# Paired heads in attention, earlier first rows on ScalarE, and 16 expert rows moved from TensorE to VectorE

## Chip, cores and metric

The kernel runs on one core of a Trainium2 chip. The metric is the device time of one execution in microseconds (us). Engines: TensorE (PE; its weight loads are listed apart as PEld), VectorE (DVE), ScalarE (ACT), GpSimd (POOL), SyncE (SP), and 16 DMA engines.

## What is computed

A two-layer encoder over 512 tokens of width 1024, all in float32. Cut to what matters:

```python
for l in range(DEPTH):                              # 2 layers
    z = rms_norm(x, g_mix[l]) @ w_in[l]             # split among four head groups, 4 heads x 64 each
    o_a = mixer_window(...)    # window of +-128 keys, learned sink, 2 key/value heads
    o_b = mixer_axial(...)     # normalised q and k, dense, 2 key/value heads
    o_c = mixer_dilated(...)   # gathered by stride, here as dense scores plus a mask, 2 key/value heads
    o_d = mixer_mla(...)       # low-rank latents, 64+32 wide keys per head, dense
    x = x + concat(rms_norm of each group) @ w_out[l]
    x = x + peer_ffn(rms_norm(x, g_ffn[l]), ...)    # 16384 one-neuron experts, 8 heads, top 16 each
return rms_norm(x, g_final)
```

In groups A, B and C query heads 0 and 1 share key/value head 0, and heads 2 and 3 share head 1. In `peer_ffn` every token picks 8 x 16 = 128 experts; for each one it needs the dot product of the token with the expert's row u, a Gelu, a gate, and adds weight x row v to the token's output. A row u and its row v lie together in one table, 2 x 1024 floats.

## The kernel before

The program is written by hand for each engine; the order of the instructions on an engine is the order in the code, and engines wait for each other by semaphores. Tokens lie in NT = 4 tiles of 128 partitions. A layer has these stages:

1. Norm and projection: the tiles are turned (`hT`) and multiplied with `w_in` (`z`).
2. Attention: 16 heads in the order of `HEADS` (groups A, C, B, D), each over 4 query tiles: 64 *units*. A unit u is `scores(u)` on TensorE (128 queries against up to 512 keys, into PSUM bank `t`), `maxima(u)` on VectorE, `probs(u)` on ScalarE (exponential and row sum), `turn(u)` on TensorE (the probabilities are transposed block by block), a copy `pT` out of PSUM (VectorE for even u, ScalarE for odd u), and `product(u)` on TensorE (with the values, into `OUT`). TensorE issues `scores(u + AHEAD)`, `turn(u)`, `product(u - 1)` in turn, with AHEAD = 3. `queries(i)` turns the queries of head i into `qT` (four transposes and a copy) one head ahead, and `kT` its keys for every second head (in group D for every head). In groups A, B, C the query block has 128 columns, of which 64 are the head's: the rows of `KT` that belong to the others are kept at zero, and a product multiplies with 128 value columns of which `output(i)` takes 64. Between the units VectorE also normalises the latents of group D (`between`: `c_squares`, `c_sums_q`, ... `d_sums`).
3. Output projection (`out_part`; parts 0 to 3 before the experts, parts 4 to 7 between the first expert rows), the second norm and its transposes (`hT2`), the first tile's expert queries (`q0`, `q0T`) and their scores.
4. Experts: for each of 512 *rows* n (4 tiles x 128 slots) GpSimd gathers one table row per token into a slot of a ring (`RING`, 6 slots for the first tile, 8 afterwards), 128 x 8 KB; VectorE takes the dot product (line 1477); ScalarE takes the Gelu (975), multiplies with the gate (979) and writes a diagonal matrix (985); TensorE multiplies that with row v into PSUM (765). A few rows (`on_dve`) are added by VectorE instead (`add_row`, line 1390), DVE_LAG rows after their dot product. GpSimd gathers into a slot when the row before in it is worked off (`worked_off`), strictly in order. In the first tile the four `out_part`s, the turns of tiles 1 to 3 (`norm_turned("hT2", t, ...)`) and, from row QRY_AT on, the queries of tiles 1 to 3 (`queries_part`, line 682, 64 parts, one per row) stand between the rows on TensorE, and the choice of the next tiles' experts (`route`) between them on VectorE. A query block's weights are fetched by SP when the block before in its place is done.

Results that leave PSUM go through banks given out by a plan: `psum_jobs()` lists the jobs in order, `psum_banks()` gives each a bank (from `("out", 4)` on two banks by turns), and a job waits until the job before it in its bank is copied out. Where each step stands between the rows is written out by hand in `before_row` (VectorE) and in two functions `after_row` (TensorE and ScalarE).

ScalarE's rows before the change all come after the copies of the first tile's queries:

```python
first_queries_out(4)
first_queries_turned_out(3)
first_queries_turned_out(4)
for t in range(NT):
    for s in range(SLOTS):
        n = t * SLOTS + s
        act.wait_ge(dot_done, l * ROWS + n + 1)
```

## Time and profile before

| what | us |
|---|---|
| median of 3 runs | 3364.02 |
| lowest and highest | 3363.42, 3369.94 |
| profiled execution | 3361.93 |
| its span (first to last instruction) | 3360.1 |

| engine | busy us | share of the span |
|---|---|---|
| TensorE matmul | 2862.6 | 85% |
| TensorE weight load | 1292.1 | 38% |
| VectorE | 1966.7 | 59% |
| ScalarE | 1243.2 | 37% |
| GpSimd | 1129.3 | 34% |

The mean granted TensorE clock is 0.986 of full speed; the DMA engines moved 1146 MB, 341 GB/s over the span. Busy shares are averages over stages with different limits, so a stage is read by itself. One float32 matmul is two MATMUL records, each with its weight load; a transpose is one. Matmuls overlap, and a record's end is modelled: what a matmul costs in a dense stretch is the distance of the starts, not its listed duration.

### The profile page before, as it was taken

What the parts mean: (1) busy time and instruction counts of PE and PEld (TensorE: products, weight loads), DVE (VectorE), ACT (ScalarE), POOL (GpSimd) and SP (SyncE); (2) the same over time, 40 slices, a digit from 0 to 9 for tenths busy, and PEclk for the clock granted to TensorE, in tenths of its full rate; (3) what the DMA queues carried; (4) which work ended last, traced back from release to release, by engine and by line L of the source; (5) the groups of instructions that cost most, each with busy time, mean ns of one, the idle gap of its engine ahead of it and who ended that gap; (6) DMA issues with size and microseconds to landing.
All of it is one profiled execution on the core that took longest, in us unless ns stands there. A gap on an engine that the chain in (4) does not pass through costs nothing.

```text
span 3360.1 us, 28617 instructions
## 1 busy us (share of the span) xinstructions
PE 2862.6 (85%) x7912; PEld 1292.1 (38%) x7912; DVE 1966.7 (59%) x4515; ACT 1243.2 (37%) x3766; POOL 1129.3 (34%) x1047
## 2 busy tenths in 40 slices
PE   8899999978777787777798999999787777777777
PEld 4576445523322332222245764454233223322222
DVE  1564774666855685544415657646778547855444
ACT  1253433333333333433313634433333333334333
POOL 1100443343443354333211003433444333443332
PEclk9999999999999999999999999999999999999999
DMA  4211899999999999999832128999999999999997
GB/s 177 82 51 51 331 401 390 374 421 421 421 422 421 421 418 421 421 422 421 365 114 82 51 90 340 402 389 365 422 421 422 421 421 420 420 420 422 422 421 327
DMA packets 166284, 1146.03 MB, mean 341 GB/s; under 512 B 21360, under 2 KB 21872, under 8 KB 33520
## 3 DMA queue, kind: packets, MB, share of 16 engines
q0 software_dynamic: 147456, 1073.81, 78.0%
q1 hardware_dynamic: 18672, 70.40, 5.5%
q8 instruction: 67, 1.10, 0.1%
q14 instruction: 89, 0.73, 0.1%
HBM read 1142.03 MB, written 2.10 MB: 341 GB/s over the span
## 4 chain that ended last, share of the span: by engine, by line
DMA 42%; PE 40%; DVE 11%; ACT 4%; issue 2%; POOL 1%; DVEq 1%; ACTq 0%; POOLq 0%
DMA WB<-in_peer_uv_dram,SH 19%; PE BK L765 16%; DMA QK<-in_peer_uv_dram,SH 12%; DMA HT<-in_peer_uv_dram,SH 8%; PE BK L501 6%; PE BK L682 5%; DMA SH<-in_peer_uv_dram,SH 3%; PE BK L597 3%; PE BK L576 3%; DVE WB L1477 3%; PE BK L635 2%; PE BK L655 2%; ACT SH L985 1%; PE BK L584 1%; DVE QK L1477 1%
## 5 line engine op out<-in xcount | busy, mean ns | idle before, releaser
L765 PE MATMUL BK<-WB,SH 128*128 128x512 f32 x2192 | 1075.8, 620 | 232.7 <-ACT SH L985 232.1
L1477 DVE CUSTOM_DVE_ANT_0 WB<-WB,H 128x1024 f32<-128x1024 f32 x552 | 673.8, 1224 | 526.1 <-DMA WB<-in_peer_uv_dram,SH 525.9
L460 POOL DMA_INDIRECT WB<-in_peer_uv_dram,SH x552 | 593.3, 1075 | 849.9 <-PE BK L765 815.1
L765 PEld LDWEIGHTS BK<-WB,SH 128*128 128x128 f32 x2192 | 395.4, 193 | 868.9 <-ACT SH L985 530.3
L975 ACT ACTIVATE SH<-SH 128x1 f32<-128x1 f32 x1024 | 206.9, 202 | 1379.3 <-DVE SH L1477 1377.9
L765 PE MATMUL BK<-HT,SH 128*128 128x512 f32 x768 | 377.2, 618 | 106.5 <-ACT SH L985 103.8
L985 ACT ACTIVATE SH<-ID,SH 128x128 f32<-128x128 f32 x1016 | 407.7, 401 | 33.2
L460 POOL DMA_INDIRECT SH<-in_peer_uv_dram,SH x140 | 144.6, 1033 | 623.6 <-DVE SH L1345 395.3
L1477 DVE CUSTOM_DVE_ANT_0 HT<-HT,H 128x1024 f32<-128x1024 f32 x192 | 234.7, 1225 | 181.8 <-DMA HT<-in_peer_uv_dram,SH 181.8
L765 PE MATMUL BK<-SH 128*128 128x512 f32 x552 | 271.8, 615 | 55.3 <-ACT SH L985 55.3
L765 PE MATMUL BK<-QK,SH 128*128 128x512 f32 x552 | 273.9, 619 | 47.3 <-ACT SH L985 47.0
L979 ACT ACTIVATE SH<-SH 128x1 f32<-128x1 f32 x1024 | 301.4, 294 | 34.2
L460 POOL DMA_INDIRECT HT<-in_peer_uv_dram,SH x192 | 196.0, 1021 | 292.9 <-PE BK L765 282.6
L765 PEld LDWEIGHTS BK<-HT,SH 128*128 128x128 f32 x768 | 133.9, 190 | 344.0 <-ACT SH L985 229.4
L1477 DVE CUSTOM_DVE_ANT_0 QK<-QK,H 128x1024 f32<-128x1024 f32 x140 | 171.5, 1225 | 146.5 <-DMA QK<-in_peer_uv_dram,SH 146.4
L1477 DVE CUSTOM_DVE_ANT_0 SH<-SH,H 128x1024 f32<-128x1024 f32 x140 | 171.2, 1223 | 109.9 <-DMA SH<-in_peer_uv_dram,SH 109.9
L460 POOL DMA_INDIRECT QK<-in_peer_uv_dram,SH x140 | 150.2, 1073 | 206.9 <-PE BK L765 196.9
L501 PE MATMUL BK<-WB,HT 128*128 128x488 f32 x512 | 211.0, 573 | 0.0
L682 PE MATMUL BK<-HT,WB 128*128 128x384 f32 x512 | 186.1, 486 | 0.0
L765 PEld LDWEIGHTS BK<-SH 128*128 128x128 f32 x552 | 99.2, 192 | 215.2 <-ACT SH L985 128.5
L765 PEld LDWEIGHTS BK<-QK,SH 128*128 128x128 f32 x552 | 99.3, 193 | 206.6 <-ACT SH L985 124.3
L1005 DVE COPY SH<-BK 128x512 f32<-128x512 f32 (+3 forms) x92 | 59.4, 647 | 181.0 <-PE BK L501 165.9
(151 smaller groups left out, 2424.9 us busy)
## 6 DMA issues: line engine op xcount, KB each, us to landing
WB<-in_w_q_dram SPq DMA_DIRECT2D x56, 512.0 KB, 7.8
WB<-in_w_in_dram SPq DMA_DIRECT2D x8, 1952.0 KB, 9.2
WB<-in_peer_uv_dram,SH POOLq DMA_INDIRECT x552, 15.1
QRY<-in_w_out_dram SPq DMA_DIRECT2D x2, 4096.0 KB, 13.0
QRY<-in_masks_dram SPq DMA_DIRECT2D x4, 1024.0 KB, 16.7
HT<-in_peer_uv_dram,SH POOLq DMA_INDIRECT x192, 15.3
SH<-in_peer_uv_dram,SH POOLq DMA_INDIRECT x140, 14.9
QK<-in_peer_uv_dram,SH POOLq DMA_INDIRECT x140, 15.2
```

The source lines that it names most:

```text
L460: nc.gpsimd.indirect_dma_start(out=RING[RING_AT[n]], out_offset=None, in_=table, in_offset=bass.IndirectOffsetOnAxis(ap=IDX[t % 2][:, s:s ...
L501: ins = nc.tensor.matmul(b[:, 0:ZC], HT[:, k, t * P:(t + 1) * P], WZ[c][:, k, :], start=(k == 0), stop=(k == KD - 1))
L576: nc.tensor.matmul(BK[:, t, ks], QT[0:w, i % 2, t * P:(t + 1) * P], keys[:, ks], start=True, stop=True).then_inc(s_full, 1)
L597: ins = nc.tensor.matmul(OUT[:, t, :], PT[:, u % 3, kt * P:(kt + 1) * P], v, start=(kt == key_tiles(u)[0]), stop=(kt == key_tiles(u)[-1]))
L635: ins = nc.tensor.matmul(b, HT[:, k, t * P:(t + 1) * P], WO[:, k, n * 512:(n + 1) * 512], start=(k == 0), stop=(k == KD - 1))
L655: ins = nc.tensor.matmul(b.rearrange("p (a n) -> p a n", n=P), HT[:, k, 0:P], wq[:, a0 % QB:a0 % QB + a1 - a0, k, :], start=(k == 0), stop ...
L682: ins = nc.tensor.matmul(b[:, 0:SEQ - P], WQ[WQ_FROM + i % QB][:, k, :], HT[:, k, P:SEQ], start=(k == 0), stop=(k == KD - 1))
L765: ins = nc.tensor.matmul(YV[t % 2][:, b, :], DIAG[:, PE_ROWS[n] % NDIAG, :], RING[RING_AT[n]][:, D + b * 512:D + (b + 1) * 512], start=(n ...
L975: nc.scalar.activation(AGELU[:, s:s + 1], ADOT[:, s:s + 1], ACT.Gelu).then_inc(gelu_done, 1)
L979: nc.scalar.activation(WGT[:, s:s + 1], AGELU[:, s:s + 1], ACT.Copy, scale=GATE[t % 2][:, s:s + 1]).then_inc(w_done, 1)
L985: nc.scalar.activation(DIAG[:, PE_ROWS[n] % NDIAG, :], ID[:], ACT.Copy, scale=WGT[:, s:s + 1]).then_inc(diag_ready, 1)
L1477: v.tensor_tensor_reduce(out=u, in0=u, in1=H[:, t, :], scale=1.0, scalar=0.0, op0=ALU.mult, op1=ALU.add, accum_out=ADOT[:, s:s + 1])\
```

## The change

Eight things are changed together:

- In groups A, B and C two query heads are handled as a pair: the columns of `w_in` (and `w_out`'s rows, gains and sinks) are reordered on the host so that the pair's queries are neighbours; one `qT` job turns both, and one `kT` job both key heads. Units of a pair alternate (head 0 tile 0, head 1 tile 0, head 0 tile 1, ...), and a unit's scores use 64 rows, from partition 0 or 64.
- `product` multiplies with 64 value columns; `output` scales two heads at once.
- Scores are issued two at a time at even units, AHEAD = 2.
- `c_squares` is cut into four, one per tile, and the sums behind it move by one or two units.
- On ScalarE rows 0 to 3 move ahead of `first_queries_out(4)`, rows 4 and 5 ahead of `first_queries_turned_out(4)`.
- Rows 4 and 5 and every fourth row of 44 to 104 (16 rows) go to VectorE; DVE_LAG = 2.
- The turns of `hT2` move on TensorE from after rows 8, 24, 40 to after rows 16, 32, 43, and behind `out` 5 and `out` 7 in the order of the banks; VectorE's residuals, norms and routes move by 1 to 8 rows; QRY_AT = 45.
- The zeroing of `KT` at the start of a layer goes.

The diff, cut to its core:

```diff
-QRY_AT = 43
+QRY_AT = 45
...
-    return n < 4
+    return n < 6 or 44 <= n < 108 and n % 4 == 0
...
-DVE_LAG = 3
+DVE_LAG = 2
...
+LATENT = 12
-AHEAD = 3
+AHEAD = 2
...
-             ("out", 3), ("q0", 2), ("q0", 3), ("q0T", 2), ("q0", 4), ("q0T", 3), ("q0T", 4), ("out", 4), ("hT2", 2),
-             ("hT2", 3), ("out", 5), ("out", 6), ("hT2", 4), ("hT2", 5), ("out", 7), ("hT2", 6), ("hT2", 7)]
+             ("out", 3), ("q0", 2), ("q0", 3), ("q0T", 2), ("q0", 4), ("q0T", 3), ("q0T", 4), ("out", 4), ("out", 5),
+             ("hT2", 2), ("hT2", 3), ("out", 6), ("out", 7), ("hT2", 4), ("hT2", 5), ("hT2", 6), ("hT2", 7)]
...
+def unit(u):
+    if u >= LATENT * NT:
+        return u // NT, u % NT
+    return u // (2 * NT) * 2 + u % 2, u // 2 % NT
...
+TURNED_AT = {i * NT - (2 * NT if i <= LATENT else NT): i for i in [*range(2, LATENT + 1, 2), *range(LATENT + 1, len(HEADS))]}
+OUTPUT_AT = {last_unit(i) + 1: i for i in [*range(0, LATENT, 2), *range(LATENT, len(HEADS))]}
...
                 def scores(u):
-                    w = MQ if g == 3 else P
-                    keys = KTM[:, h % 2, :] if g == 3 else KT[:, (h // 2) % 2, :]
+                    w = slice(0, MQ) if g == 3 else slice(h % 2 * HD, (h % 2 + 1) * HD)
+                    keys = KTM[:, h % 2, :] if g == 3 else KT[w, i // NH % 2, :]
...
-                    nc.tensor.matmul(BK[:, t, ks], QT[0:w, i % 2, t * P:(t + 1) * P], keys[:, ks],
+                    nc.tensor.matmul(BK[:, u % NT, ks], QT[w, q_at(i), t * P:(t + 1) * P], keys[:, ks],
                                      start=True, stop=True).then_inc(s_full, 1)
...
                 def product(u):
-                        c = g * GRP + GROUP_W + 2 * HD
-                        v = VD[:, kt, h // 2 * P:h // 2 * P + P] if g == 3 else Z[:, kt, c:c + P]
-                        ins = nc.tensor.matmul(OUT[:, t, :], PT[:, u % 3, kt * P:(kt + 1) * P], v,
+                        c = g * GRP + GROUP_W + 2 * HD + h % 2 * HD
+                        v = VD[:, kt, h * HD:(h + 1) * HD] if g == 3 else Z[:, kt, c:c + HD]
+                        ins = nc.tensor.matmul(OUT[:, t, i % 2 * HD:(i % 2 + 1) * HD], PT[:, u % 3, kt * P:(kt + 1) * P], v,
...
                 for u in range(UNITS):
-                    if u % NT == 0 and u // NT + 1 < len(HEADS):
-                        queries(u // NT + 1)
-                    if u + AHEAD < UNITS:
+                    if u in TURNED_AT:
+                        queries(TURNED_AT[u])
+                    if u % 2 == 0 and u + AHEAD < UNITS:
                         scores(u + AHEAD)
+                        scores(u + AHEAD + 1)
...
@@ TensorE, after_row @@
-                        elif s == 8:
+                        elif s == 16:
                             norm_turned("hT2", 1, NT + 2)
-                        elif s == 24:
+                        elif s == 32:
                             norm_turned("hT2", 2, NT + 3)
-                        elif s == 40:
+                        elif s == 43:
                             norm_turned("hT2", 3, NT + 4)
...
@@ ScalarE @@
+                for n in range(4):
+                    row(n)
                 first_queries_out(4)
                 first_queries_turned_out(3)
+                row(4)
+                row(5)
                 first_queries_turned_out(4)
...
+                for n in range(ROWS):
+                    if n >= 6:
+                        row(n)
+                    after_row(n // SLOTS, n % SLOTS)
...
@@ VectorE @@
-                v.memset(KT, 0.0)
...
-                def c_squares():
-                    freed(dve, l, ("z", ZCH * NT - 2))
-                    v.tensor_tensor(SCR_M, zc, zc, ALU.mult)
+                def c_squares(t):
+                    if t == 0:
+                        freed(dve, l, ("z", ZCH * NT - 2))
+                    v.tensor_tensor(SCR_M[:, t], zc[:, t], zc[:, t], ALU.mult)
...
@@ VectorE, before_row @@
-                        elif s == 5:
-                            second_norm(1)
+                        elif s == 9:
+                            second_norm(1)
-                        elif s == 11:
+                        elif s == 13:
                             residual(4)
-                        elif s == 19:
+                        elif s == 21:
                             residual(5)
...
-                        elif s == 28:
+                        elif s == 30:
                             residual(6)
-                        elif s == 35:
+                        elif s == 38:
                             residual(7)
```

## Rows read from the trace of the kernel before

**Rows 1.** Busy time by stage: start:end, length, engines (instructions), PE clock, DMA share, GB/s.
```profile
121.00:157.00 36.00, 27.15 (x153) 20.94 (x151) 25.85 (x77) 18.99 (x49) 11.77 (x4) 0.91 0.48 190
...
186.00:305.00 119.00, 117.77 (x740) 88.67 (x738) 64.16 (x141) 64.74 (x153) 0.00 (x0) 1.00 0.11 44
...
350.00:360.00 10.00, 8.09 (x36) 4.53 (x34) 3.57 (x4) 7.48 (x15) 1.68 (x1) 1.00 0.15 43
...
480.00:660.00 180.00, 180.00 (x491) 91.87 (x490) 102.00 (x234) 60.66 (x200) 67.69 (x60) 1.00 0.99 387
...
700.00:1660.00 960.00, 761.01 (x1598) 277.79 (x1597) 595.26 (x1305) 358.57 (x1169) 397.04 (x386) 0.98 1.01 421
```
(The engines are PE, PEld, DVE, ACT and POOL, in this order.)

**Rows 2.** Timeline of GpSimd's gathers: start, duration; in brackets the wait before.
```profile
560.32 0.94 POOL L460 DMA_INDIRECT SH<-in_peer_uv_dram,SH  x1 [2.07 <-PE BK L765]
...
572.35 0.94 POOL L460 DMA_INDIRECT WB<-in_peer_uv_dram,SH  x1 [2.07 <-PE BK L765]
```

**Rows 3.** Timeline of TensorE in the query stage.
```profile
659.17 1.88 PE L765 MATMUL BK<-WB,SH 128*128 128x512 f32 x4
660.89 1.45 PE L682 MATMUL BK<-HT,WB 128*128 128x384 f32 x4
```

**Rows 4.** DMA issues by destination and source: queue, count, size, median us to landing.
```profile
WB<-in_w_q_dram SPq DMA_DIRECT2D x56, 512.0 KB, 7.8
```

**Rows 5.** Timeline of ScalarE and VectorE, 343 to 358 us.
```profile
343.48 1.06 ACT L779 ACTIVATE H<-X 128x1024 f32<-128x1024 f32 x1
...
351.65 0.58 ACT L776 COPY H<-BK 128x512 f32<-128x512 f32 x1 [7.03 <-PE BK L655]
...
353.59 1.28 ACT L975 ACT_TABLE_LOAD   x1
...
354.88 0.20 ACT L975 ACTIVATE SH<-SH 128x1 f32<-128x1 f32 x1
355.18 0.30 ACT L979 ACTIVATE SH<-SH 128x1 f32<-128x1 f32 x1
...
355.51 1.28 DVE L1390 SCALAR_TENSOR_TENSOR X<-SH,X 128x1024 f32<-128x1024 f32 x1 [9.20 <-ACT SH L979]
356.71 1.22 DVE L1477 CUSTOM_DVE_ANT_0 WB<-WB,H 128x1024 f32<-128x1024 f32 x1
```

**Rows 6.** Timeline of GpSimd's gathers at the start of the expert rows.
```profile
344.50 0.94 POOL L460 DMA_INDIRECT WB<-in_peer_uv_dram,SH  x1 [0.30 <-issue]
357.06 1.68 POOL L460 DMA_INDIRECT SH<-in_peer_uv_dram,SH  x1 [11.62 <-DVE X L1390]
...
367.96 1.68 POOL L460 DMA_INDIRECT WB<-in_peer_uv_dram,SH  x1 [1.91 <-DVE X L1390]
```

**Rows 7.** Timeline of TensorE, 376 to 426 us: second halves of two turns.
```profile
379.77 0.66 PE L485 MATMUL BK<-ID,H 128*128 128x128 f32 x4 [1.66 <-DVE X L1254]
...
424.81 0.66 PE L485 MATMUL BK<-ID,H 128*128 128x128 f32 x4 [2.72 <-DVE X L1254]
```

**Rows 8.** Timeline of TensorE in dense attention, one unit.
```profile
201.91 1.02 PE L576 MATMUL BK<-QK 128*128 128x512 f32 x2
202.77 0.60 PE L584 MATMUL BK<-ID,SH 128*128 128x128 f32 x4
203.21 1.06 PE L597 MATMUL BK<-SH 128*128 128x128 f32 x8
```

**Rows 9.** Timeline of TensorE's weight loads for one expert row, TensorE idle before.
```profile
1501.50 0.30 PEld L765 LDWEIGHTS BK<-HT,SH 128*128 128x128 f32 x2 [1.33 <-ACT SH L985]
1502.04 0.19 PEld L765 LDWEIGHTS BK<-HT,SH 128*128 128x128 f32 x1 [0.24 <-issue]
```

**Rows 10.** Timeline of VectorE and TensorE at the start of attention.
```profile
126.14 3.91 DVE L1100 TENSOR_TENSOR HT<-SH 128x1536 f32<-128x1536 f32 x1
...
130.60 0.79 PE L597 MATMUL BK<-SH 128*128 128x128 f32 x2 [3.73 <-DVE SH L1005]
```

**Rows 11.** Busy time of the stage after it, columns as in rows 1.
```profile
131.00:137.00 6.00, 6.00 (x23) 4.57 (x23) 3.25 (x9) 1.49 (x5) 2.34 (x1) 0.53 1.03 412
```

More of the change, by code:

```diff
@@ L1227, in _ @@
                 for u in range(UNITS):
-                    if u % NT == 0 and u // NT + 1 < len(HEADS):
-                        keys(u // NT + 1)
+                    if u in TURNED_AT:
+                        keys(TURNED_AT[u])
                     if u + AHEAD < UNITS:
@@ L1528, in blocks @@
         return w.reshape(DEPTH, k, P, n, -1).transpose(0, 3, 2, 1, 4).reshape(DEPTH, n, P, -1)
+    order = _np.arange(a["w_in"].shape[2])
+    for g in range(3):
+        order[g * GRP:g * GRP + GROUP_W] = (order[g * GRP:g * GRP + GROUP_W].reshape(2, 2, HD).swapaxes(0, 1).reshape(-1))
+    mixed = _np.arange(D).reshape(4, 2, 2, HD)
+    mixed[0:3] = mixed[0:3].swapaxes(1, 2).copy()
+    mixed = mixed.reshape(-1)
     feeds = {
-        "x": a["x"], "w_in": blocks(a["w_in"], ZCH), "w_out": blocks(a["w_out"], 1)[:, 0],
+        "x": a["x"], "w_in": blocks(a["w_in"][:, :, order], ZCH),
+        "w_out": blocks(a["w_out"][:, mixed], 1)[:, 0],
         "w_q": blocks(a["peer_w_q"], HC), "w_uq": blocks(a["mla_w_uq"], 1)[:, 0], "w_ukv": a["mla_w_ukv"],
```

180 lines of the change are left out of this document (97 added, 83 removed).

## The prediction

> **What bounds the kernel now.** I began with the busy time by stage, and read it for the first of the two layers; the second repeats it 1670 us later. Five stages matter [rows 1]. Attention's dense part (186 to 305 us) has TensorE busy 117.8 of 119 us: there TensorE sets the pace. From 350 to 360 us, when the expert rows begin, no engine is the limit: the DMA engines are 15% busy, 43 GB/s. From 480 to 660 us TensorE is busy for all 180 us, and 60 gathers are issued, one per 3.0 us. From 700 to 1660 us 386 gathers are issued in 960 us, 2.49 us each, at 421 GB/s and a full DMA share: a row is 128 x 8 KB = 1.05 MB, and 1.05 MB at 421 GB/s is 2.49 us. That last stage is bound by the DMA engines, and nothing in the diff touches its rows. So the change is worth, per layer, what it takes off the time until the first gather (A), plus what it takes off the DMA engines' lost time between the first gather and about row 112 (G); after that everything is only shifted.
>
> The gather queue shows why 480 to 660 is slow: five gathers in a row leave at exactly 3.01 us, each held 2.07 us by TensorE's row matmul [rows 2]. TensorE alternates there one expert row and one part of the next tiles' queries: a row from 659.17 to 660.89 takes 1.72 us [rows 3], which leaves 1.29 us for the part, and its busy time is the whole stage [rows 1]. TensorE is the pacemaker.
>
> **The change, part by part.**
>
> *Rows moved to VectorE, 16 per layer, every fourth of rows 44 to 104.* Each takes 1.72 us from TensorE [rows 3], 27.5 us in all. Four rows then cost TensorE 3 x 1.72 + 4 x 1.29 = 10.3 us, 2.58 us a row. The DMA engines need 2.49 us a row [rows 1], and in this stage also fetch 12 query-weight blocks again (12 of the 28 per layer in [rows 4], 512 KB each, 6.3 MB, 15 us at 421 GB/s, spread over 64 rows 0.23 us), so 2.72. The slower of the two decides: 2.72 against 3.01, 64 rows x 0.29 = 18 us at best. TensorE would still be 95% loaded, the weights wait for it, and the same stage ran at 387 GB/s with a DMA share of 0.99 [rows 1], so the engines may not give the full 421 beside the weights; I take 2.82 us, 12 us gained, bounds 3 and 18. VectorE pays 16 multiply-adds of 1.28 us [rows 5], 20 us on top of 102 in 180: it stays under 75%. A row on VectorE is added two rows after its dot product, so its slot is free about 2.5 + 1.2 + 1.3 = 5 us after the row's turn, against about 4 for a row on TensorE that does not queue; queued behind it on GpSimd is every later gather. Six slots over a cycle of some 9 us of landing and 5 to 6 us of holding give 2.4 us a row, below 2.8, so this wait stays covered. The query parts start two rows later (43 to 45), which moves their copies and the weight fetches behind them on SP by two rows and costs nothing, because TensorE is no longer the limit there.
>
> *ScalarE's first rows ahead of the last first-tile queries.* Today the sixth gather leaves at 344.50 and the seventh at 357.06 [rows 6]. The seventh waits for VectorE's add of row 0 at 355.51, which waited 9.20 us for ScalarE's weight; ScalarE was at the copy of the last queries until 351.65, held 7.03 us by TensorE [rows 5]. The dot product of row 0 was there before 344. Afterwards ScalarE goes on from its squares (end 344.6) with a table load (1.28), the Gelu (0.20) and the weight (0.30) [rows 5]: weight at 346.5. With the lag cut from 3 to 2 VectorE adds row 0 ahead of the third dot product, 346.6 to 347.9, and the seventh gather leaves at 348.0, 9 us earlier. The following adds and dot products alternate at 1.28 + 1.22 us [rows 5], so the three gathers after it leave at 350.3, 352.7 and 355.1, the last of them at 367.96 today [rows 6]. Queued behind the moved rows on ScalarE are the copies of the last queries: the last of them now also stands behind row 5, whose dot product ends at about 356.1 in that sequence, so TensorE's last scores and its first output part start some 3.6 us later; it is spared rows 4 and 5 (2 x 1.72 = 3.4 us). From there I followed TensorE's rows and output parts in its order, and up to the gather of row 22 the lead stays 9 to 10 us.
>
> *Where that lead goes.* The transposes of the normalised tiles move on TensorE from after rows 8, 24 and 40 to after rows 16, 32 and 43, behind output parts 5 and 7 in the bank order. The second half of each turn now takes the bank of part 5 (or 7), which VectorE frees at its row 21 (38). Today VectorE must be 3 rows further than TensorE at the first turn and 4 at the second, and TensorE waits 1.66 and 2.72 us [rows 7]; then 5 and 6 rows. With a row per 2.5 us and a landing of 8 to 9 us I make these waits some 4.5 and 6 us: 10.5 against 4.4, 6 us more. Behind them stand TensorE's next rows, so the slots and the gathers; the six slots can't cover it. Net 4 us, bounds 0 (all given back) and 10 (VectorE far enough ahead). So G = 12 + 4 = 16 us, bounds 4 and 24.
>
> *Queries and keys turned in pairs.* Six query turns and three key turns of four transposes go; four take 0.44 us [rows 8]. Six of the nine lie in the dense part: 2.6 us.
>
> *Scores from partitions 0 and 64.* A unit's scores are two passes (float32) of 0.43 us [rows 8]. No row shows a 64-row matmul. Least: the two heads' passes follow each other as now, and each change between array shapes costs the tail by which a group outlasts its pace, 0.60 - 0.44 = 0.16 us, twice per pair: 16 dense pairs x 0.32 = 5 us lost. Most: the heads run side by side, 16 x 0.86 = 13.7 us gained. If the order is kept and only the first head's second pass meets the second head's first, 16 x 0.43 = 6.9 us. I take 4, nearest the last with a part of the tail.
> The Trainium skill, "TensorEngine Tiling (Array Packing)", section "Key Properties", says that a change of the tiling mode drains the array, which speaks against this edit; no row here shows such a change. By it the term would be my lower one.
>
> *Products of 64 columns instead of 128.* Eight matmul records of a unit's product start 0.11 us apart [rows 8]: 128 columns and a weight load each. On an idle array a second weight load follows the first by 0.30 - 0.19 = 0.11 us [rows 9], so the loads alone hold that pace. I take 0; if the loads could go faster, half the stream would be saved, 0.055 us x 384 records of the 48 dense units = 21 us, the other bound.
>
> *Pairs interleaved, a lead of 2 units instead of 3, sums of squares in quarters.* At the start of attention VectorE holds one 3.91 us operation, TensorE waits 3.73 us for the copy queued behind it [rows 10], and then runs six us at a granted clock of 0.53 [rows 11], near the lower of its levels (1.2 GHz): some 3 us more. Cut in four this wait nearly goes. But VectorE is busy 25.9 of 36 us in this opening stage [rows 1], with pauses between its dependent steps, and becomes what sets it; it also copies one key tile less and scales two heads at once. I take 2.5 us, bounds 0 and 6. In the dense part a lead of one pair leaves some 4 us between a pair's scores and its turns, against some 2.5 us for maximum, exponential and their handovers: covered, without much to spare.
>
> A = 2.6 + 4 + 0 + 2.5 = 9 us, bounds about -2 and 35.
>
> **Sum.** Two layers x (9 + 16) = 50 us. The profiled execution took 3361.9 us (span 3360.1 and 1.8 around it); 3361.9 - 50 = 3312, and the median of the runs stands 2.1 us above the profiled one: 3314 us.
>
> **The rivals.**
> - *Products at half price*: TensorE's dense attention would shrink by a further 21 us a layer: 3314 - 42 = 3272. For it: the stream is halved. Against it: [rows 9].
> - *Attention brings nothing*: the shape changes and the shorter lead eat what the transposes give. A = 0: 3314 + 18 = 3332. For it: VectorE's long steps sit between the pairs; against: the slack of 1.5 us.
> - *The query stage keeps its pace*: slots released by VectorE come too late, or the DMA engines give no more than 387 GB/s beside the weights. G falls to 7: 3314 + 18 = 3332; with part of the second rival too, 3342. For it: the DMA share of 0.99 already; against: the constant 3.01 us.
> - *Slower*: the clock. With products streaming half as long and two heads' scores sharing the array, the chip may grant 1.2 GHz, as it did from 131 to 137 us after a pause [rows 11]. TensorE's work then takes twice as long: dense attention (119 us) in full would add 2 x 119 us, 3552 us. It decides from 25 us of TensorE work per layer at the lower level, which cancels the gain. Against it: over the whole opening stage TensorE was busy 27 of 36 us, far less densely than the dense part will be, and was still granted 0.91 with that dip inside [rows 1].
>
> **How the numbers follow.** Chances: forecast 0.55 (own range 3298 to 3326), half-price products 0.12, attention nothing 0.14, query stage unchanged 0.14, slower 0.05. The range 3270 to 3344 holds all but the last and some of the tails. A measurement here tells about 0.2% (7 us) from no change; faster 0.93, within it 0.03, slower 0.04.
>
> **What would show it.** Gathers in the query stage 2.7 to 2.85 us apart, TensorE there under 97% busy. The seventh gather about 3.5 us after the sixth instead of 12.6. Waits of 4 to 6 us of TensorE's transposes for VectorE's residual after rows 16 and 32. Product records still 0.11 us apart; a pair's scores 1.3 us. No clock row under 0.9 at the start of attention. Wrong would be: gathers still at 3.0 us, scores of a pair at 1.7 us or more, or a lower clock in the dense part.

## The result, and the profile after

The changed kernel takes 3344.36 us (median of 5 runs, 3341.26 to 3349.79) against 3364.35 us (3363.42 to 3369.94) for the kernel before: a ratio of 0.9942, interval 0.9929 to 0.9955, 20 us or 0.6% faster. Forecast were 50 us (3314 us, range 3270 to 3344). The direction was right, the size was not.

The stages of the changed kernel's first layer, the first five as in [rows 1] and with the same columns, the last two new:

```profile
121.00:157.00 36.00, 27.70 (x118) 19.52 (x118) 24.87 (x64) 16.24 (x41) 10.47 (x4) 0.67 0.49 190
186.00:305.00 119.00, 113.50 (x738) 84.01 (x739) 64.91 (x142) 65.28 (x153) 0.00 (x0) 1.00 0.12 45
350.00:360.00 10.00, 6.02 (x29) 3.95 (x28) 9.53 (x24) 4.05 (x13) 5.98 (x4) 0.89 0.99 397
480.00:660.00 180.00, 173.33 (x469) 87.53 (x470) 126.66 (x260) 61.09 (x197) 83.51 (x65) 0.99 1.01 416
700.00:1660.00 960.00, 759.51 (x1595) 277.53 (x1593) 594.95 (x1306) 357.92 (x1167) 393.37 (x382) 0.98 1.01 420
125.00:165.00 40.00, 31.56 (x149) 23.14 (x150) 27.40 (x70) 16.48 (x44) 6.61 (x2) 0.70 0.35 139
380.00:480.00 100.00, 81.64 (x192) 36.54 (x190) 67.63 (x192) 40.80 (x114) 35.00 (x33) 0.91 0.87 338
```

The last two stages in the kernel before:

```profile
125.00:165.00 40.00, 29.78 (x168) 22.58 (x166) 27.76 (x81) 18.85 (x52) 8.19 (x2) 0.91 0.36 142
380.00:480.00 100.00, 92.13 (x229) 40.77 (x228) 77.85 (x216) 46.18 (x130) 42.99 (x37) 1.00 0.98 395
```

Three things are to be seen. The query stage (480 to 660) is bound by the DMA engines now: 65 gathers, a DMA share of 1.01, TensorE 6.7 us short of full. The first rows after 350 us fill the DMA engines (share 0.99 against 0.15). But between the two, from 380 to 480 us, the share fell from 0.98 to 0.87 and TensorE's granted clock from 1.00 to 0.91; and in attention's opening stage the clock fell from 0.91 to 0.70.

A budget follows from the starts of four gathers: the first (row 0), that of row 49 (the query parts begin), that of row 108, and the last (row 511). "Attention" is for layer 1 the time until the first gather, for layer 2 the time from layer 1's last gather to layer 2's first. Times in us, layer 1 / layer 2, from the profiled executions; a clock is the mean of 40 us of the opening (125 to 165 us, and the same place before layer 2's first gather).

| kernel | median of runs | attention | row 0 to 49 | row 49 to 108 | opening's clock |
|---|---|---|---|---|---|
| before | 3364.4 | 331.1 / 340.4 | 142.1 / 140.9 | 179.2 / 179.2 | 0.91 / 0.91 |
| changed | 3344.4 | 329.7 / 341.9 | 147.4 / 145.3 | 165.4 / 163.9 | 0.70 / 0.57 |
| attention alone | 3364.7 | 328.7 / 345.5 | 142.0 / 144.0 | 179.2 / 179.2 | 0.70 / 0.60 |
| rows alone | 3345.1 | 330.4 / 340.2 | 147.7 / 147.1 | 163.7 / 166.0 | 0.91 / 0.91 |
| squares later | 3346.6 | 333.6 / 340.2 | 146.4 / 147.2 | 165.1 / 165.4 | 0.67 / 0.74 |
| turns at old places | 3319.6 | 330.0 / 336.5 | 138.0 / 134.2 | 166.1 / 165.3 | 0.70 / 0.79 |
| + residuals earlier | 3315.2 | 328.4 / 343.1 | 133.4 / 130.4 | 165.8 / 164.9 | 0.70 / 0.74 |
| + wide products | 3315.0 | 325.8 / 335.1 | 134.7 / 134.3 | 165.6 / 165.6 | 0.91 / 0.91 |
| + full scores | 3320.8 | 330.1 / 339.8 | 133.9 / 136.2 | 166.7 / 165.8 | 0.91 / 0.91 |
| + no rows on VectorE | 3347.8 | 326.4 / 340.4 | 136.3 / 134.3 | 178.1 / 178.2 | 0.83 / 0.62 |
| residuals in step | 3313.5 | 327.6 / 337.4 | 131.3 / 131.5 | 165.4 / 166.2 | 0.74 / 0.70 |
| waits filled | 3334.6 | 330.9 / 337.3 | 142.0 / 142.7 | 165.5 / 164.9 | 0.66 / 0.79 |

(Each "+" is one edit on "turns at old places". In "wide products" one head of a pair overwrites the other and in "full scores" the two are summed, so that only their time counts. All but the medians comes from one execution each; "rows alone" has the attention of the kernel before, and a further run with that attention had 333.0 / 339.7 us, so a layer's attention differs by some 2 us from one execution to the next.) For the changed kernel: attention +1.4 / -1.5, start of the rows -5.3 / -4.4, query stage +13.8 / +15.3. The rest of a layer (rows 108 to 511) gives -2 / 0.

*Query stage and start.* Gathers of the changed kernel, as in [rows 2, 6]:

```profile
346.73 1.68 POOL L490 DMA_INDIRECT SH<-in_peer_uv_dram,SH  x1 [2.66 <-DVE X L1436]
...
354.31 1.68 POOL L490 DMA_INDIRECT WB<-in_peer_uv_dram,SH  x1 [0.84 <-DVE X L1436]
...
562.91 0.94 POOL L490 DMA_INDIRECT WB<-in_peer_uv_dram,SH  x1 [1.74 <-PE BK L797]
565.91 0.94 POOL L490 DMA_INDIRECT WB<-in_peer_uv_dram,SH  x1 [2.07 <-PE BK L797]
```

The seventh gather left at 346.73, 3.6 us after the sixth (343.12) instead of 12.6, and the tenth at 354.31 instead of 367.96. The two gathers of the query stage shown are still 3.00 us apart, as many others there; between them some follow faster, and the mean from row 49 to row 108 is 165.4 / 59 = 2.80 us. The lead at row 22 was 9.2 us (392.1 against 401.3).

*The two turns.* TensorE, as in [rows 7], with the rows behind:

```profile
396.95 1.11 PE L515 MATMUL BK<-ID,H 128*128 128x128 f32 x4 [4.71 <-DVE X L1300]
397.85 3.62 PE L797 MATMUL BK<-WB,SH 128*128 128x512 f32 x4
...
449.34 1.11 PE L515 MATMUL BK<-ID,H 128*128 128x128 f32 x4 [7.57 <-DVE X L1300]
450.25 6.84 PE L797 MATMUL BK<-WB,SH 128*128 128x512 f32 x12
```

The waits are 4.71 and 7.57 us (4.5 and 6 were forecast). Behind the first, four transposes take 1.11 us and a row of four matmuls 3.62, where they took 0.66 and 1.88: TensorE runs at the lower of its two levels (1.2 GHz) after each wait, with a granted clock of 0.53 from 395 to 400 us. The second layer repeats it, with waits of 5.12 and 7.34 us.

*Dense attention.* TensorE's matmuls of one pair, as in [rows 8]:

```profile
206.19 1.13 PE L607 MATMUL BK<-QK 64*128 64x512 f32 x4
207.25 0.66 PE L615 MATMUL BK<-ID,SH 128*128 128x128 f32 x4
207.75 1.00 PE L628 MATMUL BK<-SH 128*128 128x64 f32 x8
...
210.08 1.13 PE L607 MATMUL BK<-QK 64*128 64x512 f32 x4
```

The four weight loads of the pair's scores:

```profile
206.19 0.30 PEld L607 LDWEIGHTS BK<-QK 64*128 64x128 f32 x4
```

Two heads' scores take 1.06 us (206.19 to 207.25) where two units took 1.72, and eight product records of half the width keep their pace: 0.84 us from 207.75 to the next line at 208.59, 0.105 each. This pair takes 3.89 us, two units took 4.4. But over the dense part TensorE is now idle 5.5 of 119 us; it was idle 1.2. What is left of the gain is seen between two steps that both kernels have, the turn of group D's latents and the first matmuls of the output projection. Before:

```profile
157.54 1.61 PE L513 MATMUL BK<-ID,SH 128*128 128x128 f32 x12 [0.32 <-DVE SH L1112]
...
289.89 10.47 PE L635 MATMUL BK<-QRY,HT 128*128 128x512 f32 x24
```

After:

```profile
160.39 1.53 PE L543 MATMUL BK<-ID,SH 128*128 128x128 f32 x12 [0.77 <-DVE SH L1154]
...
288.44 10.52 PE L667 MATMUL BK<-QRY,HT 128*128 128x512 f32 x24
```

From one to the other it is 132.35 us before and 128.05 after (132.3 and 128.8 in layer 2). Of 8.8 us less work on TensorE, 4.3 us came through; its idle time grew by 4.5 (3.1 to 7.6).

*The opening stage.* GpSimd's rotary, VectorE's quarters of the squares and the product behind them on TensorE, as in [rows 10]:

```profile
124.62 3.42 POOL L475 TENSOR_TENSOR SH<-SH,ROPE 128x1536 f32<-128x1536 f32 x1
124.97 3.49 DVE L1142 TENSOR_TENSOR HT<-SH 128x384 f32<-128x384 f32 x1
128.19 3.56 POOL L477 TENSOR_TENSOR SH<-SH 128x1536 f32<-128x1536 f32 x1
129.01 1.11 PE L628 MATMUL BK<-SH 128*128 128x64 f32 x4 [3.63 <-DVE SH L1047]
129.85 2.32 DVE L1142 TENSOR_TENSOR HT<-SH 128x384 f32<-128x384 f32 x1
133.29 0.56 DVE L1142 TENSOR_TENSOR HT<-SH 128x384 f32<-128x384 f32 x1
```

A quarter needs 0.56 us. The first two took 3.49 and 2.32 us, and each ended 0.42 us after the GpSimd operation that had started before it (124.97 + 3.49 = 128.46 against 124.62 + 3.42 = 128.04; 132.17 against 131.75). So a quarter waited out the rest of the GpSimd operation under way, and cutting the squares moved nothing: TensorE still waited 3.63 us. The Trainium skill, "SBUF — State Buffer", section "Who interferes with whom", says that a VectorE instruction with two SBUF inputs contends with a GpSimd instruction that reads SBUF; the 0.42 us agree with it.

### The profile page after: what moved, and what is told of

It is laid out like the page before. It is cut to its first block, busy times and chain, and to the rows that moved or that the text cites. A ratio compares the mean times of both kernels' runs of the same rounds, so it can differ in the third digit from the quotient of the medians.

```text
span 3342.6 us, 28092 instructions
## 1 busy us (share of the span) xinstructions
PE 2805.7 (84%) x7696; PEld 1257.0 (38%) x7696; DVE 2004.5 (60%) x4521; ACT 1230.0 (37%) x3718; POOL 1148.0 (34%) x1047
## 3 DMA queue, kind: packets, MB, share of 16 engines
q8 instruction: 65, 1.06, 0.1%
## 4 chain that ended last, share of the span: by engine, by line
DMA 46%; PE 36%; DVE 11%; ACT 5%; issue 2%; DVEq 1%; POOL 0%; ACTq 0%
DMA WB<-in_peer_uv_dram,SH 19%; PE BK L797 15%; DMA QK<-in_peer_uv_dram,SH 14%; DMA HT<-in_peer_uv_dram,SH 10%; PE BK L531 6%; PE BK L667 3%; PE BK L628 2%; DVE WB L1522 2%; PE BK L714 2%; PE BK L607 2%; ACT SH L962 1%; DMA SH<-in_peer_uv_dram,SH 1%; DVE QK L1522 1%; PE BK L687 1%; DVE HT L1522 1%
## 5 line engine op out<-in xcount | busy, mean ns | idle before, releaser
L797 PE MATMUL BK<-WB,SH 128*128 128x512 f32 x2088 | 1032.2, 624 | 237.0 <-ACT SH L962 236.5
L490 POOL DMA_INDIRECT WB<-in_peer_uv_dram,SH x552 | 608.5, 1102 | 843.7 <-PE BK L797 752.0
L797 PEld LDWEIGHTS BK<-WB,SH 128*128 128x128 f32 x2088 | 376.8, 194 | 858.4 <-ACT SH L962 540.7
L962 ACT ACTIVATE SH<-ID,SH 128x128 f32<-128x128 f32 x980 | 393.2, 401 | 32.0
L490 POOL DMA_INDIRECT SH<-in_peer_uv_dram,SH x140 | 152.4, 1088 | 624.0 <-DVE SH L1391 398.3
L1522 DVE CUSTOM_DVE_ANT_0 HT<-HT,H 128x1024 f32<-128x1024 f32 x192 | 234.6, 1224 | 179.2 <-DMA HT<-in_peer_uv_dram,SH 179.2
L797 PE MATMUL BK<-SH 128*128 128x512 f32 x512 | 254.8, 621 | 63.6 <-ACT SH L962 63.5
L797 PEld LDWEIGHTS BK<-SH 128*128 128x128 f32 x512 | 91.5, 192 | 214.9 <-ACT SH L962 135.4
L1047 DVE COPY SH<-BK 128x512 f32<-128x512 f32 (+4 forms) x92 | 59.6, 649 | 187.9 <-PE BK L531 165.7
## 6 DMA issues: line engine op xcount, KB each, us to landing
HT<-in_peer_uv_dram,SH POOLq DMA_INDIRECT x192, 15.3
```

Source lines behind the costliest of these rows:

```text
L490: nc.gpsimd.indirect_dma_start(out=RING[RING_AT[n]], out_offset=None, in_=table, in_offset=bass.IndirectOffsetOnAxis(ap=IDX[t % 2][:, s:s ...
L797: ins = nc.tensor.matmul(YV[t % 2][:, b, :], DIAG[:, PE_ROWS[n] % NDIAG, :], RING[RING_AT[n]][:, D + b * 512:D + (b + 1) * 512], start=(n ...
L962: nc.scalar.activation(DIAG[:, PE_ROWS[n] % NDIAG, :], ID[:], ACT.Copy, scale=WGT[:, s:s + 1]).then_inc(diag_ready, 1)
L1047: v.tensor_copy(dst, src).then_inc(dve_free, 1)
L1522: v.tensor_tensor_reduce(out=u, in0=u, in1=H[:, t, :], scale=1.0, scalar=0.0, op0=ALU.mult, op1=ALU.add, accum_out=ADOT[:, s:s + 1])\
```

## The experiments

**The two halves apart.** Attention alone takes every hunk on heads, units, score and product shapes and the squares; rows alone takes these:

```
OUT_STEPS, QRY_AT, on_dve, DVE_LAG, the rows ahead on ScalarE,
and the places in after_row and before_row
```

> The attention half of the change alone: heads in pairs, the lead of two units, the squares in quarters, half-wide products; the expert rows as before. Theory (the two halves do not touch each other, and attention in all brought nothing, because what the pairs save in the dense part is lost in the opening stage): first gather of layer 1 at 329 to 331 us, the granted clock near 0.5 from 131 to 149 us as in the changed kernel, gathers in the query stage 3.0 us apart again; 3360 to 3366 us. Rival (attention did bring the 9 us a layer that were forecast, and the rows part lost it): 3344 to 3350 us.

> The expert-row half alone: first rows early on ScalarE, turns moved behind output parts 5 and 7, 16 rows on VectorE; attention as before. Theory: it carries the whole result, 3343 to 3350 us; TensorE's two turns wait 4 to 8 us each, and the clock falls after them. Rival (the sparser attention is what lowers the clock later too, or the halves disturb each other): the waits come without a lower clock and the lead of 9 us is kept, 3325 to 3335 us.

Attention alone: 3364.7 us, ratio 0.9996 (0.9986 to 1.0005). Rows alone: 3345.07, ratio 0.9936 (0.9919 to 0.9953). Both as the first theory had it: the rows carry the whole result, the pairs none of it. The opening stage of attention alone has the low clock:

```profile
125.00:165.00 40.00, 31.61 (x154) 23.17 (x150) 28.81 (x75) 18.00 (x49) 8.13 (x3) 0.70 0.39 155
```

The stage from 380 to 480 us of rows alone has the hole in the DMA share:

```profile
380.00:480.00 100.00, 82.53 (x194) 36.75 (x192) 68.67 (x194) 40.89 (x114) 35.41 (x33) 0.91 0.87 339
```

So each half brings its own loss.

**The squares later.**

```
-MLA_AT = 13
+MLA_AT = 17
-between = {0: c_squares(0), 1: c_squares(1), ...   12: c_norm(3)
+between = {4: c_squares(0), 5: c_squares(1), ...   16: c_norm(3)
```

> The changed kernel with the quarters of the squares four units later (units 4 to 7 instead of 0 to 3, all that hangs on them four units later too), when GpSimd's rotary should be over. Theory (the first quarters are stretched by GpSimd's operations beside them, TensorE pauses for the copy behind them, and the clock that falls then stays down through the opening stage): each quarter 0.56 us, no pause of 3.6 us, clock 0.9 or more from 131 to 157 us, first gather 4 to 9 us earlier, 3326 to 3338 us. Rival (the pairs with half-wide products keep TensorE too idle, and the clock falls anyway): clock 0.5 to 0.6 again, 3341 to 3349 us.

3346.55 us, ratio 0.9934 (0.9916 to 0.9951): nothing gained, the theory fell. In its trace the 3.6 us wait is gone, and the clock is 1.00 from 125 to 131 us; then the first quarter still meets the end of GpSimd's last operation (it ends 0.41 us after it), TensorE pauses, and the clock falls all the same:

```profile
129.53 3.45 POOL L477 TENSOR_TENSOR SH<-SH 128x1536 f32<-128x1536 f32 x1
132.06 1.33 DVE L1142 TENSOR_TENSOR HT<-SH 128x384 f32<-128x384 f32 x1
134.15 0.88 PE L628 MATMUL BK<-SH 128*128 128x64 f32 x6 [1.61 <-DVE SH L1047]
134.96 1.12 PE L607 MATMUL BK<-QK 64*128 64x256 f32 x4
```

(Timelines of GpSimd, VectorE and TensorE.) Its opening stage as a whole:

```profile
125.00:165.00 40.00, 34.06 (x160) 24.69 (x160) 24.36 (x77) 18.71 (x53) 7.69 (x3) 0.67 0.38 151
```

**The turns at their old places.**

```
 # TensorE, after_row: turn of tile 1, 2, 3 after row
-16, 32, 43
+8, 24, 40
 # VectorE, before_row: residual 4, 5, 6, 7 at row
-13, 21, 30, 38
+11, 19, 28, 35
...
```

> The changed kernel with the turns of the normalised tiles, their bank order and the residuals back at the places of the kernel before (after TensorE's rows 8, 24 and 40); ScalarE's early rows and the 16 rows on VectorE stay. Theory (the two long waits and the lower clock after them give the lead back): waits of 1.5 to 3 us, clock 0.95 or more from 380 to 480 us, the lead of 9 us still there at row 49, 3322 to 3334 us. Rival (the lead is given back anyway, by the DMA engines or by VectorE's own load, whatever the turns do): 3340 to 3348 us.

3319.62 us, ratio 0.9864 (0.9848 to 0.9881): 25 us below the changed kernel and a little under its theory's range, though of the lead of 9 us only 4.1 / 6.7 are left at row 49. The longest wait is now on TensorE at the second turn, 3.46 us:

```profile
417.57 0.66 PE L515 MATMUL BK<-ID,H 128*128 128x128 f32 x4 [3.46 <-DVE X L1300]
```

**Each score and product shape as before, and a longer lead.** Three edits on the version with the turns at their old places:

```
 # wide_products
-OUT[:, t, i % 2 * HD:(i % 2 + 1) * HD], PT[...], v (64 columns)
+OUT[:, t, :], PT[...], v (128 columns)
 # full_scores
-w = slice(h % 2 * HD, (h % 2 + 1) * HD)
+w = slice(0, P)
 # lead_4
-AHEAD = 2
+AHEAD = 4
```

> The version with the turns at their old places (3319.6 us), and every product over 128 columns again, as in the kernel before; the second head of a pair overwrites what the first head's product left, so the result is not the reference's and only the time counts. Theory (half-wide products leave the array so thinly used that the granted clock stays low from 131 to 157 us, and they save nothing, being held by the weight loads): clock back above 0.8 on average in 125 to 165 us, product records still 0.105 to 0.116 us apart, first gather of layer 1 at 322 to 327 us. Rival (the clock falls because TensorE pauses for VectorE with a lead of only one pair, whatever the width): clock and first gather as in the changed kernel, 328 to 333 us.

> The version with the turns at their old places (3319.6 us), and every score matmul of the grouped heads over all 128 partitions again (both heads of the pair are summed into each score, so the result is not the reference's and only the time counts). Theory of the pairs: two scores then take 1.72 us in place of 1.06, 0.66 us x 16 dense pairs = 10 us a layer more where TensorE is busy, less where it waits; first gather of layer 1 at 332 to 340 us. Rival (the score shapes are what holds the clock down in the opening stage): the clock there rises above 0.8 and the first gather comes at 330 us or earlier.

> The version with the turns at their old places, with scores issued two pairs ahead instead of one (a lead of four units; the latent copies of three units stand ahead of the next maximum on VectorE, or the order would lock). Theory (what the pairs save is lost to TensorE's waits for VectorE, because one pair is too short a lead, in the dense part and in the opening, and the clock falls in those pauses): TensorE's waits in 186 to 305 us go from 5.5 us to under 2 us, first gather of layer 1 at 320 to 326 us, 3300 to 3312 us in all. Rival (VectorE's own steps set the pace, or the clock falls anyway): 3316 to 3323 us.

Wide products: 3315.03 us (two runs; ratio 0.9854, 0.9834 to 0.9873), first gather at 325.8 us, clock 0.91 in both layers; eight records take 0.89 us (202.88 to 203.77), so the half width was worth 0.006 us a record. Full scores: 3320.81 us (two runs; 0.9871, 0.9851 to 0.9891), a pair's scores 1.77 us again (206.76 to 208.53), and here too the clock is back at 0.91, as its rival had it; the first gather comes at 330.1 us, no earlier than with the pairs, whose 0.7 us a pair is given up in the dense part (132.3 us from the latents' turn to the output projection, as in the kernel before). The opening stage with wide products:

```profile
125.00:165.00 40.00, 28.38 (x163) 19.65 (x162) 29.45 (x75) 17.37 (x49) 7.29 (x3) 0.91 0.36 146
```

The same with full scores:

```profile
125.00:165.00 40.00, 30.57 (x165) 22.75 (x164) 30.01 (x78) 18.21 (x50) 7.95 (x3) 0.91 0.38 154
```

TensorE's long pause before them is in both as in the changed kernel (3.64 and 3.62 us against 3.63), and the clock falls behind it in all three. But with either shape whole it is back at 1.00 from 137 us and stays there to 157; in the changed kernel it is 0.50 from 131 to 149 us, and in attention alone it comes back to 0.96 (137 to 143 us) and falls to 0.50 again. The stage from 137 to 143 us, changed kernel first, then wide products:

```profile
137.00:143.00 6.00, 5.72 (x25) 4.39 (x24) 3.70 (x10) 2.06 (x7) 0.00 (x0) 0.50 0.24 94
137.00:143.00 6.00, 4.23 (x32) 3.30 (x31) 4.77 (x15) 2.60 (x10) 0.00 (x0) 1.00 0.37 146
```

So the pause alone is not what keeps the clock down. TensorE's scores of a pair with full scores, and what follows them:

```profile
206.76 1.94 PE L607 MATMUL BK<-QK 128*128 128x512 f32 x4
208.53 0.60 PE L615 MATMUL BK<-ID,SH 128*128 128x128 f32 x4
```

The longer lead: 3359.08 us, ratio 0.9979 (0.9969 to 0.9989), 39 us worse than its base. Both its theory and its rival were wrong. TensorE waits more in the dense part, not less; the costliest row of its waits there (in all, times, longest), where its base has 3.2 us:

```profile
PE BK L628 <- DVE SH L1251: 8.2, 7, 2.0
```

And the clock falls in the dense part too, here from 186 to 245 us:

```profile
186.00:245.00 59.00, 53.73 (x313) 39.77 (x314) 30.54 (x78) 30.23 (x76) 0.00 (x0) 0.83 0.18 72
```

By the order of the code, VectorE's maxima of two pairs ahead now stand in front of the copies and outputs that TensorE needs next; that this is the cause was not tried apart.

**The residuals earlier, then in step.** First on the old places, then on the changed kernel's own places:

```
 # res_early, on the version with the turns at their old places
-residual(4) at row 11, residual(6) at row 28
+residual(4) at row 10, residual(6) at row 26
 # in_step, on the changed kernel
-residual(5) at row 21, residual(7) at row 38
+residual(5) at row 19, residual(7) at row 35
```

> The version with the turns at their old places, and the two residuals that the turns' second halves wait for one and two rows earlier on VectorE (rows 10 and 26 instead of 11 and 28). Theory (each row of separation costs the waiting turn about 1.5 us, and that wait is what is still lost of the lead): the wait of 3.46 us at the second turn goes under 1.5 us, gathers 39 to 49 come 1 to 3 us earlier, 3314 to 3320 us. Rival (VectorE then waits for the output part itself and its dot products come later by as much): 3319 to 3326 us.

> The changed kernel with its turns and bank order as they are (after TensorE's rows 16 and 32, behind output parts 5 and 7), but the two residuals that the turns wait for placed at VectorE's rows 19 and 35 instead of 21 and 38. Theory (the distance in rows between the turn and the residual that frees its bank is the cause, not the turn's place or the bank order): waits of 4.71 and 7.57 us go under 2 us, clock over 0.95 from 380 to 480 us, 3320 to 3330 us. Rival (turns behind parts 5 and 7 wait for VectorE anyway, since it is held by landing rows): waits still above 3.5 us, 3338 to 3345 us.

Earlier at the old places: 3315.24 us, ratio 0.9856 (0.984 to 0.9873), as its theory had it; the start of the rows is 4 to 5 us a layer shorter. In step at the changed kernel's places: 3313.52 us, ratio 0.9855 (0.984 to 0.987), 31 us from two numbers. It beat its own theory's range: on TensorE the waits did not shrink to 2 us, they all but vanished (0.62 us at the first turn, none at the second; 0.87 and none in layer 2):

```profile
390.73 0.66 PE L515 MATMUL BK<-ID,H 128*128 128x128 f32 x4 [0.62 <-DVE X L1300]
...
432.54 1.22 PE L515 MATMUL BK<-ID,H 128*128 128x128 f32 x8
```

With them went the low clock and the hole in the DMA share:

```profile
380.00:480.00 100.00, 92.21 (x234) 41.51 (x233) 79.94 (x208) 46.72 (x131) 45.56 (x39) 1.00 1.00 404
```

So neither the turn's place nor the bank order is the cause, but the rows between the turn on TensorE and the residual on VectorE: three at both turns again (16 to 19, 32 to 35), where the change had made them five and six.

**No rows on VectorE in the query stage.**

```
-return n < 6 or 44 <= n < 108 and n % 4 == 0
+return n < 6
```

> The version with the turns at their old places (3319.6 us) without the 16 rows of the query stage on VectorE (rows 0 to 5 stay there). Theory (those rows are what took the query stage from 3.0 to 2.8 us a gather, 12 to 14 us a layer): gathers 3.0 us apart again from row 49 to row 108, 3342 to 3350 us. Rival (part of that gain came from the start of the rows, which leaves the DMA engines ahead): under 8 us a layer lost, 3325 to 3335 us.

3347.75 us, ratio 0.9954 (0.9939 to 0.9969), 28 us above its base: rows 49 to 108 take 178.1 / 178.2 us again, 12.0 and 12.9 us more than the base, and GpSimd's gathers are 3.01 us apart behind TensorE:

```profile
563.88 0.94 POOL L490 DMA_INDIRECT WB<-in_peer_uv_dram,SH  x1 [2.07 <-PE BK L797]
566.89 0.94 POOL L490 DMA_INDIRECT SH<-in_peer_uv_dram,SH  x1 [2.07 <-PE BK L797]
```

**The waits filled with work.**

```
+for _ in range(fill):      # 5 at the first turn, 8 at the second
+    nc.tensor.matmul(b, ID[:], WO[:, 0, 0:512], start=True, stop=True)
```

> The changed kernel, with 5 and 8 matmuls of 128x512 that compute nothing needed ahead of the first and the second of the two late turns, in the bank that the turn writes next (4.3 and 6.9 us of work at the pace of an expert row, in place of the waits of 4.71 and 7.57 us). Theory (besides the waiting, TensorE loses about as much again because its granted clock falls behind each wait and the rows then run at half speed): no wait over 1.5 us at the turns, clock over 0.97 from 380 to 480 us, 4 to 8 us a layer won back, 3328 to 3337 us. Rival (the lower clock is hidden, the time is lost in the waiting alone, while which no slot comes free): the clock stays up and the time does not move, 3341 to 3349 us.

3334.56 us, ratio 0.9915 (0.99 to 0.993), 10 us below the changed kernel by the medians, as the theory had it; the intervals just touch. TensorE is held about as long as before, but at work, in the lines of the added matmuls:

```profile
392.88 4.45 PE L514 MATMUL BK<-QRY,ID 128*128 128x512 f32 x10
...
440.30 7.03 PE L514 MATMUL BK<-QRY,ID 128*128 128x512 f32 x16
```

The stage around them:

```profile
380.00:480.00 100.00, 92.00 (x231) 41.28 (x230) 72.01 (x197) 42.04 (x117) 38.38 (x35) 1.00 0.91 357
```

The clock stays at 1.00 (0.98 in layer 2, where it was 0.93), and rows 0 to 49 take 142.0 / 142.7 us: 5.4 / 2.6 us better than in the changed kernel, 10.7 / 11.2 worse than with the residuals in step. That is 8 us of the gain; the rest lies in attention, which the edit leaves alone (337.3 against 341.9 us in layer 2). These are the two prices of the waits: the low clock behind them, and the time in which TensorE is held (4.45 + 7.03 = 11.5 us of added matmuls, and a wait of 0.82 us that is left at the first turn of layer 1).

**The gains together.** First in the pair's products the first head over 128 columns, then this with the squares later, both on the version with the residuals earlier; last the three on the changed kernel with the residuals in step:

```
+wide = g == 3 or h % 2 == 0
-OUT[:, t, i % 2 * HD:(i % 2 + 1) * HD], PT[...], v
+OUT[:, t, 0 if wide else HD:P], PT[...], v (128 columns if wide)
```

> The version with the turns at their old places and the two residuals earlier (3315.2 us), and in each pair the first head's product over the 128 columns of both heads (the second head's product then writes its own 64 over the spare half), in the latent heads every product over 128 as in the kernel before. Theory (the thin use of the array by half-wide products is what lowers the clock in the opening stage, and width costs nothing): clock above 0.8 from 125 to 165 us, first gather of layer 1 at 325 to 328 us, 3302 to 3310 us. Rival (half of the products wide is too little): clock near 0.7, 3312 to 3318 us.

> As the version before it in this set, with the quarters of the squares four units later. Theory (with the clock held up by the wider products, TensorE's pause of 3.6 us behind the first quarters is the loss that is left in the opening): 3 us a layer better than without, 3296 to 3305 us. Rival (the later chain of the latents runs into the next stage, or the clock falls at the shorter pauses too): the same or slower, 3305 to 3316 us.

> The changed kernel with the two residuals at VectorE's rows 19 and 35, the first head's product of each pair 128 columns wide, and the quarters of the squares four units later: the three edits that helped, together. Theory (the start of the rows and the opening stage are separate losses, so their gains add): the opening of the version with the first head wide and the squares later (first gather at 329 us, 337 us from the last gather of layer 1 to the first of layer 2) and the rows of the version with the residuals in step, 3305 to 3311 us. Rival (the opening's clock differs from run to run by as much as these edits give): no better than 3313.5 us, 3311 to 3316 us.

3308.99 us (ratio 0.9838, 0.9824 to 0.9851), 3311.85 us (0.9846, 0.9832 to 0.9859) and 3311.62 us (0.984, 0.9827 to 0.9854). All three beat both kernels and cannot be told apart. The first is 6 us below its base, in its theory's range, though the two intervals overlap, and its profiled execution does not show where: the opening has a clock of 0.66 in both layers, as the rival had it, and that execution (3314.08 us) was the slowest of its five. The other four, which have no profile, had a mean granted clock of 0.981 to 0.985 over the whole execution, against 0.978 in the profiled one; an opening at 0.91 instead of 0.66 would raise that mean by 0.006 (an estimate: 0.25 over twice 40 of 3312 us). So the opening's clock probably differs between executions of this one kernel, but that is not shown. With the squares later the clock is 0.87 / 0.91 and the attention 328.9 / 337.0 us, and the time is no better. The three together have 0.87 / 0.83 and did not beat the first: the rival's case.

**The pairs taken away where the rows keep their lead.** The two residuals in step, on rows alone.

> The expert-row half of the change alone, with the two residuals at VectorE's rows 19 and 35; attention as in the kernel before. Theory (attention in pairs brings nothing as it stands: what its dense part gains the lower clock of the opening takes): the same as with the pairs, 3308 to 3316 us, clock 0.91 in the opening, first gather at 330 to 331 us. Rival (the pairs are worth the 9 us a layer of the forecast once the rows no longer hide it): 3326 to 3334 us.

3317.60 us, ratio 0.9859 (0.9842 to 0.9875); the opening's clock is 0.92, attention 333.0 / 339.7 us. With the pairs it was 3313.52 (runs from 3309.38 to 3317.57, here from 3316.95 to 3318.10): the pairs are worth some 4 us in all, 2 a layer, and as the intervals of the ratios overlap, that they are worth anything is not shown. The rival (9 a layer) is out. The mean granted clock of a whole execution bears out that the pairs lower it, and not only in the profiled executions: 0.976 to 0.981 in the four with the pairs, 0.983 to 0.987 in the four without; 0.975 to 0.982 in ten of attention alone, 0.982 to 0.988 in thirteen of the kernel before beside them.

## Why the prediction was wrong, step by step

In the profiled execution 17.6 of the 50 us came; 32 are missing. By the budget above, "Net 4 us" is 17.7 us short over the two layers and A 18.1; behind row 108 another 1.6 are lost, and the query stage gave 5.1 more than forecast. So two steps failed, by about as much.

- **The bound, and the budget in A and G: right.** After row 112 everything is only shifted; the stage from 700 us on is unchanged (420 GB/s, share 1.01).
- **Rows to VectorE, 12 us a layer: right.** 13.8 and 15.3 us, the DMA share 1.01 beside the weights; taking those rows away costs 12.0 and 12.9 us and gives the 3.01 us back. The caution about 387 GB/s was unneeded, the engines gave 416.
- **ScalarE's first rows, lead 9 to 10 us: right**, to the gather (346.7 against a forecast 348.0), up to row 22.
- **"Net 4 us": the first step that failed.** The two waits were forecast almost as they came (4.5 and 6; 4.71 and 7.57). Their price was not. It was reckoned as the difference to today's waits, 10.5 - 4.4 = 6 us. But today's waits cost little, since the DMA engines stayed nearly full beside them: their share was 1.00 and more around the first, and fell to 0.92 and 0.85 from 425 to 440 us, behind the second, some 2 us of DMA time (an estimate from these shares). Behind the new ones it fell to 0.70, 0.30 and 0.86 from 395 to 410 us and to 0.60 and 0.00 from 445 to 455, some 13 us. Once the rows start early, shorter waits are not free either: with the turns at their old places the waits of 3.5 and 3.9 us a layer went with 4.6 and 3.8 us that the earlier residuals won back. And a second price was left out, the low clock behind each. Measured, they cost 16.1 / 13.8 us a layer (rows 0 to 49, changed kernel against residuals in step), of which about 5.4 / 2.6 are the clock's, by the run with the waits filled. Without them the start is worth 10.8 / 9.4 us, at the upper bound of 10; with them it came to -5.3 / -4.4, under the lower bound of 0. [rows 11] had shown what TensorE's clock does after a pause; the argument used it for the opening of attention and for a rival, but not for a wait that it had itself forecast.
- **Score pairs, 4 us: too low for TensorE's own time.** 0.66 us a pair, 10.6 for 16 pairs, nearly the bound for heads side by side (0.86): the four weight loads go out together and the passes overlap, with 0.20 us left over one head's scores. The Trainium skill, "TensorEngine Tiling (Array Packing)", "Key Properties", has both rules, the drain at a change of mode and tiles that work in parallel; here the second outweighed the first, 1.06 us for the pair against 1.72.
- **Products of 64 columns at nothing: right.** 0.105 us a record against 0.111.
- **"Covered, without much to spare": wrong.** In the dense part the lead of one pair did not cover VectorE's steps. Transposes and scores were to give 2.6 + 4 = 6.6 us; 4.3 and 3.5 came, as 4.5 us of the first layer's saving went into TensorE's waits.
- **Opening stage +2.5 (0 to 6): wrong in sign, the second step that failed.** The latents' turn starts at 160.39 us where it started at 157.54: 2.9 us are lost, and 5.0 in layer 2. The wait that the quarters were to remove stayed (3.63 us), as VectorE was held by GpSimd's operations, and the clock was 0.70 / 0.57 against 0.91. With the products 128 wide again the clock is 0.91 and the turn starts at 156.37; with the scores over all partitions again it is 0.91 too. That the narrow shapes together go with the low clock there is shown; how the chip decides it is not.
- **A = 9 us a layer: came to 1.4 and -1.5.** The gain in the dense part (4.3 and 3.5) and the loss in the opening (2.9 and 5.0) cancel. The rival "attention brings nothing" was this; the "slower" rival named the clock, but looked for it in the dense part, where it stayed at 1.00.

The version with the residuals in step took 3313.5 us, the forecast's number, but by luck and not by its parts: in its profiled execution (3309.4 us) attention gave 3.5 and 3.0 us a layer instead of 9, and the rows 22.5 and 23.7, to the last one, instead of 16.

## What to carry to other kernels

A wait is priced by what covers it, not by how much longer it is than the last one: a wait beside DMA engines that stay full costs little (some 2 us for 4.4 in the kernel before); where they run dry it costs nearly its whole length (10.7 and 11.2 us a layer for some 12 here), and the rows at the lower clock that follow it besides. When a step is moved on one engine, the step on the other engine that frees its buffer must be moved by as many of that engine's rows: two and three rows here were worth 31 us. And an operation is cut into parts only after looking at why it is long; a part that waits for another engine's instruction can wait nearly as long as the whole (3.49 us for the first quarter, 3.91 for the uncut operation).

## What was not expected of the hardware

- Filling a wait with useless matmuls made the kernel faster, by 10 us in the medians and 8 in the rows behind the waits: 5 + 8 matmuls a layer kept the clock at 1.00 where it had been 0.91.
- Halving the width of a product (64 columns for 128) saved 0.006 us a record, and in the opening stage went with a clock of 0.57 to 0.83 in every profiled kernel with all products and scores narrow; with either shape whole it was 0.91, though TensorE's 3.6 us pause was the same. It differs between the layers of one execution, and attention's time scatters too (336.5 to 345.5 us in layer 2, at a lead of one pair).
- Two heads' float32 scores from partitions 0 to 63 and 64 to 127 run nearly side by side: 1.06 us for the pair, 0.86 for one (128 rows); of the 8.8 us that paired heads saved TensorE from the latents' turn on, 4.3 came through, as it then waited longer.
